# A transformer stack's beginning: first modulation by column halves, first projections between them

**Profile.** The page is one execution under the profiler, slowest core; times in us unless marked ns, Lnnn a source line. Parts: engine busy times, 40 slices in busy tenths (PEclk is TensorE's granted clock), DMA queues, the critical chain, the costliest instruction groups (busy, mean ns, idle before and its releaser), DMA issues.

```text
span 1098.5 us, 14738 instructions
## 1 busy us (share of the span) xinstructions
PE 1005.2 (92%) x5742; PEld 827.4 (75%) x5742; DVE 721.7 (66%) x1105; ACT 539.8 (49%) x859; POOL 60.4 (6%) x47
## 2 busy tenths in 40 slices
PE   4798798999999989999899999988999899988895
PEld 2484477989898866777798989866787777767784
DVE  2477658877776676555885554586455587884475
ACT  2355354654463154554454546345656476637472
POOL 0000000500000000000150000000000000110000
PEclk8798699999998889999999999999999899998998
DMA  9766446879896467332688865535343155540040
GB/s 329 281 209 224 150 144 209 274 264 332 304 327 245 144 236 267 118 114 77 198 286 246 244 192 176 196 109 179 119 143 123 49 192 178 183 157 20 30 153 38
DMA packets 105303, 204.85 MB, mean 186 GB/s; under 512 B 3834, under 2 KB 38100, under 8 KB 105236
## 3 DMA queue, kind: packets, MB, share of 16 engines
q1 hardware_dynamic: 102180, 193.25, 52.0%
q0 software_dynamic: 3056, 10.67, 3.6%
HBM read 202.76 MB, written 1.15 MB: 186 GB/s over the span
## 4 chain that ended last, share of the span: by engine, by line
PE 69%; DVE 17%; ACT 6%; DMA 4%; issue 4%; SPq 1%; DVEq 0%; ACTq 0%
PE bank L1545 13%; PE bank L1547 13%; PE bank L1546 13%; PE bank L1599 5%; PE bank L1600 5%; PE bank L1601 5%; DVE w_lo L1699 4%; PE bank L1658 4%; DMA raw<-in_ada_w 3%; PE bank L1620 3%; PE bank L1640 2%; ACT w_hi L1220 2%; PE bank L1448 1%; ACT probs L1400 1%; DMA raw<-in_mlp_w 1%
## 5 line engine op out<-in xcount | busy, mean ns | idle before, releaser
L1699 DVE TENSOR_TENSOR w_lo<-raw,w_hi 128x2048 fp32r<-128x2048 f32 (+2 forms) x134 | 309.4, 2317 | 163.0 <-ACT w_hi L1220 161.9
L1220 ACT ACTIVATE w_hi<-raw 128x2048 fp32r<-128x2048 f32 (+2 forms) x134 | 248.2, 1856 | 132.9 <-PE bank L1547 86.1
L1545 PE MATMUL bank<-w_lo,ht_hi 128*128 128x512 f32 (+1 forms) x544 | 220.8, 406 | 14.9 <-issue 4.0
L1547 PE MATMUL bank<-w_hi,ht_lo 128*128 128x512 f32 (+1 forms) x528 | 207.8, 394 | 0.0
L1546 PE MATMUL bank<-w_hi,ht_hi 128*128 128x512 f32 (+1 forms) x528 | 207.5, 393 | 0.0
L1545 PEld LDWEIGHTS bank<-w_lo,ht_hi 128*128 128x128 f32 x544 | 105.1, 193 | 42.0 <-issue 16.8
L1599 PE MATMUL bank<-ht_hi,w_lo 128*128 128x256 f32 x448 | 127.5, 285 | 1.3 <-DVE w_lo L1699 1.3
L1600 PE MATMUL bank<-ht_lo,w_hi 128*128 128x256 f32 x448 | 126.7, 283 | 0.0
L1601 PE MATMUL bank<-ht_hi,w_hi 128*128 128x256 f32 x448 | 126.7, 283 | 0.0
L1547 PEld LDWEIGHTS bank<-w_hi,ht_lo 128*128 128x128 f32 x528 | 101.4, 192 | 22.0
L1546 PEld LDWEIGHTS bank<-w_hi,ht_hi 128*128 128x128 f32 x528 | 102.2, 194 | 19.5 <-issue 0.2
(11 more groups left out here) (222 smaller groups left out, 1327.2 us busy)
## 6 DMA issues: line engine op xcount, KB each, us to landing
raw<-in_mlp_w SPq DMA_DIRECT2D x64, 1024.0 KB, 6.0
raw<-in_ada_w SPq DMA_DIRECT2D x48, 1024.0 KB, 5.1
raw<-in_a_w_in SPq DMA_DIRECT2D x16, 1024.0 KB, 5.3
raw<-in_c_w_in SPq DMA_DIRECT2D x12, 1024.0 KB, 5.5
raw<-in_b_w_in SPq DMA_DIRECT2D x10, 1024.0 KB, 5.0
raw<-in_ple_w_gate SPq DMA_DIRECT2D x8, 1024.0 KB, 5.0
raw<-in_ab_w_in SPq DMA_DIRECT2D x4, 1024.0 KB, 11.0
raw<-in_ab_w_out SPq DMA_DIRECT2D x4, 1024.0 KB, 5.2
```

Of the source, the lines that this page charges most:

```text
L1220: nc.scalar.activation(split_parts(n)[0], raw_tile(t), ACT.Copy).then_inc(high_done, 1)
L1545: nc.tensor.matmul(dst, a_hi[:, c, rows], lo[:, k, :], start=it["first"] and k == 0, stop=False)
L1547: mm = nc.tensor.matmul(dst, a_lo[:, c, rows], hi[:, k, :], start=False, stop=it["last"] and k == it["kc"] - 1)
L1699: nc.vector.tensor_tensor(lo, raw_tile(split[n]), hi.bitcast(F32), ALU.subtract).then_inc(low_done, 1)
```

**Starting point.**

| what | value |
|---|---|
| median of 3 runs | 1097.64 us |
| the profiled execution's time, and its span | 1100.35 us, 1098.5 us |
| TensorE busy over the span | 1005.2 us, 92% |
| VectorE and ScalarE busy over the span | 721.7 us and 539.8 us |
| 0 to 10 us: TensorE busy, moved | 0.00 us, 202 GB/s |
| 10 to 20 us: TensorE busy, granted clock, moved | 6.64 us, 0.93, 396 GB/s |
| 20 to 30 us: the same | 8.38 us, 0.55, 410 GB/s |
| 30 to 41.5 us: the same | 4.01 us, 0.75, 394 GB/s |
| 41.5 to 60 us: the same | 18.50 us, 0.88, 139 GB/s |
| 60 to 80 us: the same | 19.27 us, 1.00, 220 GB/s |
| 60 to 80 us: VectorE and ScalarE busy | 16.84 us and 10.75 us |

**Task.**

```python
def ada_modulation(c, w, b):
    m = jax.nn.silu(c) @ w + b          # w is 1024 x 3072
    shift, scale, gate = jnp.split(m[:, None, :], 3, axis=-1)
    return shift, scale, 1.0 + gate
...
h = x * (1.0 + scale) + shift           # x is 256 x 1024
y = mixer_ab(h, cos, sin, ...)
...
def mixer_ab(h, cos, sin, w_in, q_norm, w_uq, w_uiq, sinks, w_out):
    aq, ak, av, cq, bk, bv, bik, biw = _split_widths(h @ w_in, AB_WIDTHS)
    aq = apply_rope(aq.reshape(Bn, S, A_Q_HEADS, HEAD_DIM), cos, sin)
    ...
    cq = rms_norm(cq, q_norm)
    biq = apply_rope((cq @ w_uiq).reshape(Bn, S, B_IDX_HEADS, B_IDX_DIM), cos, sin)
```

**Patch.** The eight tiles of the first modulation are cut the other way: 512 rows by 512 columns, first half of shift and scale (four tiles), then the second half. Each half gets its own column sums, its own affine step (early_affine) and its own split of x. The second four tiles are loaded into tok, which holds nothing yet, so that they wait for no slot. The vectors come turned in one input, so that one transfer replaces seven and two transposes fall away. The first-depth tiles of low and aq run on TensorE between the products of the second half, each pass of 128 tokens by itself; keys go ahead of biq.

```diff
-    job("turn_vectors")
-    uses[1] -= 1
-    ada_tiles(4, 2)
-    columns(0, 0, (0,))
+    def early_product(part, half, k, bank):
+        w = R["ada_w"][0, 0].rearrange("(k p) n -> p k n", p=P)
+        a = part * D + 512 * half
+        tile(w[:, k:k + 4, a:a + 512], 4, 512, "product")
...
+    for part in range(2):
+        early_product(part, 0, 0, 2 + part)
+        early_product(part, 0, 4, 2 + part)
     early = [job("turn_early", (4 + 2 * half, 5 + 2 * half), src="x", a=4 * half, n=4, dst="ht", wait=0,
-                 affine=("affine", 0)) for half in range(2)]
+                 affine=("early", half + 1)) for half in range(2)]
     early = [{**it, "turned": True} for it in early]
+    early_columns(0, 0, 0)
+    early_columns(1, 0, 1)
+    split_rows("x", KD, "ht", 0, ("early", 1), turned=early, halves=(0,))
     add("first_split")
-    ada_tiles(4, 3)
-    columns(0, 1, (1,))
...
-    split_rows("x", KD, "ht", 0, ("affine", 0), turned=early)
-    add("rope_tables")
...
-    low(0)
-    low = low(1)
+    early_product(0, 1, 0, 2)
+    low(0, 0, ts=(0,))
+    early_product(0, 1, 4, 2)
+    low(0, 1, ts=(1,))
+    early_product(1, 1, 0, 3)
+    early_columns(0, 1, 4)
+    early_product(1, 1, 4, 3)
+    aq(0, 0, ts=(0,))
+    early_columns(1, 1, 5)
+    aq(0, 0, ts=(1,))
+    add("next_high", until=2)
+    split_rows("x", KD, "ht", 0, ("early", 2), turned=early, halves=(1,))
+    add("rope_tables")
+    low = low(1, 1)
...
-    aq(0)
+    aq = aq(1, 2)
     split_rows("cq", 2, "plt", cq_rows, ("vec", VEC_B["q_norm"]), halves=(0,), pairs=(4, 5))
-    aq = aq(1, 2)
...
-    biq = opened(R["ab_w_uiq"][0], 0, 512, 2, "plt", ("tok", 1792, 1.0, 512), (2, 3))(0, 2)
     keys(0, 2)
+    keys = keys(1, 2)
+    biq = opened(R["ab_w_uiq"][0], 0, 512, 2, "plt", ("tok", 1792, 1.0, 512), (2, 3))(0, 1)
...
-    given = [tiles[:4] + split[:1] + tiles[4:8] + split[1:2], 2]
+    given = [products[:4] + split[:1] + products[4:5] + split[1:2] + products[5:8] + split[2:3], 3]
...
             def vectors():
+                sp.dma_start(vec[:, :], R["vectors"]).then_inc(vec_in, 16)
                 sp.dma_start(consts[:, :], R["consts"][:, 0:N_KEPT]).then_inc(const_in, 16)
-                sp.dma_start(vec_rows[0:96, 0, :], ada_rows).then_inc(vec_in, 16)
...
-                if r == 2:
                     early()
-                if r == 5:
+                if r == 4:
                     sp.dma_start(x[:, :, :], R["x"][0].rearrange("(t p) d -> p t d", p=P)).then_inc(x_in, 16)
```

More of the change, by code:

```diff
@@ L73 @@
 _at = 0
-for _name, _n in (("ident", P), ("ones", 1), ("sel", 2), ("axcos", T * HD), ("axsin", T * HD), ("near", GRID),
+for _name, _n in (("ident", P), ("ones", 1), ("sel", 2), ("four", 1), ("axcos", T * HD), ("axsin", T * HD), ("near", GRID),
                   ("causal", P), ("window", P), ("invf", HD), ("sign", HD)):
@@ L100, in constants @@
     put("sel", np.stack([np.isin(np.arange(P), (32 * c, 64 + 32 * c)) for c in range(2)], 1))
+    put("four", np.isin(np.arange(P), (0, 32, 64, 96))[:, None])
     put("causal", np.where(col <= row, 0.0, -MASKED))
@@ L494, in x_rows, with early_columns @@
         split_rows("x", KD, "ht", 0, ("vec", gain), halves=(half,))
-    job("turn_vectors")
-    uses[1] -= 1
-    ada_tiles(4, 2)
-    columns(0, 0, (0,))
+    tick("ada", 8)
+    def early_product(part, half, k, bank):
+        w = R["ada_w"][0, 0].rearrange("(k p) n -> p k n", p=P)
+        a = part * D + 512 * half
+        tile(w[:, k:k + 4, a:a + 512], 4, 512, "product")
+        if k == 0:
+            early_bank[part, half] = banks((bank,))
+        early_rows[part, half] = add("early_product", n=tiles[-1]["n"], part=part, half=half, k=k, banks=early_bank[part, half])
+    def early_columns(part, half, bank):
+        add("early_columns", part=part, half=half, first=half == part == 0, after=evicted(early_rows[part, half]), banks=banks((bank,)),
+            job=tick("job"))
+    early_bank, early_rows = {}, {}
+    for part in range(2):
+        early_product(part, 0, 0, 2 + part)
+        early_product(part, 0, 4, 2 + part)
     early = [job("turn_early", (4 + 2 * half, 5 + 2 * half), src="x", a=4 * half, n=4, dst="ht", wait=0,
-                 affine=("affine", 0)) for half in range(2)]
+                 affine=("early", half + 1)) for half in range(2)]
     early = [{**it, "turned": True} for it in early]
+    early_columns(0, 0, 0)
+    early_columns(1, 0, 1)
+    split_rows("x", KD, "ht", 0, ("early", 1), turned=early, halves=(0,))
     add("first_split")
-    ada_tiles(4, 3)
-    columns(0, 1, (1,))
     w = R["ab_w_in"][0]
-    split_rows("x", KD, "ht", 0, ("affine", 0), turned=early)
-    add("rope_tables")
     low = opened(w, 512, 512, KD, "ht", ("tok", 512, 1.0, 512), (0, 1))
@@ L519, in make_plan @@
     ak_rows = count["rows"]
-    aq(0)
+    aq = aq(1, 2)
     split_rows("cq", 2, "plt", cq_rows, ("vec", VEC_B["q_norm"]), halves=(0,), pairs=(4, 5))
-    aq = aq(1, 2)
     add("rope", what=[(0, 8, None, HD)], rows=rows(), after=evicted(aq))
     aq_rows = count["rows"]
-    biq = opened(R["ab_w_uiq"][0], 0, 512, 2, "plt", ("tok", 1792, 1.0, 512), (2, 3))(0, 2)
     keys(0, 2)
+    keys = keys(1, 2)
+    biq = opened(R["ab_w_uiq"][0], 0, 512, 2, "plt", ("tok", 1792, 1.0, 512), (2, 3))(0, 1)
     aq_turned = turn_all([2304, 2432], 4, evicted(low), ak_rows, (6,)) + turn_all([0, 128, 256, 384], 0, evicted(aq), aq_rows, (4, 5))
-    keys = keys(1, 1)
     add("rope", what=[(1792, 8, None, HD)], rows=rows(), after=evicted(biq))
@@ L821, in make_plan @@
     split = [t for t in tiles if t["kind"] == "split"]
-    given = [tiles[:4] + split[:1] + tiles[4:8] + split[1:2], 2]
-    for t in tiles[8:]:
+    products = [t for t in tiles if t["kind"] == "product"]
+    for i, t in enumerate(products[4:8]):
+        t["apart"] = i
+    given = [products[:4] + split[:1] + products[4:5] + split[1:2] + products[5:8] + split[2:3], 3]
+    for t in tiles:
+        if t in products[:8]:
+            continue
         if t["kind"] != "split":
@@ L841, in make_plan @@
     for t in order:
+        if "apart" in t:
+            t["slot"], t["full"], t["old"] = RAW_SLOTS + t["apart"], 16, None
+            continue
         slot = min(range(RAW_SLOTS), key=lambda i: (held[i]["turn"] if held[i] else -1, i))
@@ L921, in block_kernel @@
         rpb_in_rows = over(probs_t, 0, "rpb_in_rows", [16, 7, 31])
-        vec_rows = over(qkt, 4 * D, "vec_rows", [P, 2, P])
         early_consts = over(qkt, 8 * D, "early_consts", [P, N_CONST - N_KEPT])
@@ L937, in block_kernel @@
         bank = [ctx.enter_context(nc.psum_tensor(f"bank{b}", [P, 512], F32)) for b in range(8)]
-        raw_in = [sem(f"raw_in{i}") for i in range(RAW_SLOTS)]
+        raw_in = [sem(f"raw_in{i}") for i in range(RAW_SLOTS + 4)]
         const_in = sem("const_in")
@@ L970, in block_kernel @@
         silu_ready = sem("silu_ready")
+        early_affine = sem("early_affine")
         affine_ready = sem("affine_ready")
@@ L1001, in raw_tile @@
         def raw_tile(t):
+            if "apart" in t:
+                return tok[:, t["apart"] // 2, TILE * (t["apart"] % 2):TILE * (t["apart"] % 2 + 1)]
             return raw[:, t["slot"], 0:t["kc"] * t["cols"]]
@@ L1070, in _ @@
         def _(sp):
-            ada_rows = R["ada_b"].rearrange("l s (j p) -> (l s j) p", p=P)
-            ln_rows = [R[n].rearrange("l s (j p) -> (l s j) p", p=P) for n in ("ln_g", "ln_b")]
             def vectors():
+                sp.dma_start(vec[:, :], R["vectors"]).then_inc(vec_in, 16)
                 sp.dma_start(consts[:, :], R["consts"][:, 0:N_KEPT]).then_inc(const_in, 16)
-                sp.dma_start(vec_rows[0:96, 0, :], ada_rows).then_inc(vec_in, 16)
[L1077 to L1081, removed]
             def early():
@@ L1151, in _ @@
                 else:
-                    pool.wait_ge(product_done, 8)
+                    pool.wait_ge(product_done, 9)
                     gate_bias(0)
@@ L1228, in _ @@
             squared = [0]
-            act.wait_ge(bank_free[0], 1)
+            act.wait_ge(vec_in, 16)
             nc.scalar.activation(cs[:, 1, :], vec[:, VEC_A["c"]:VEC_A["c"] + KD], ACT.Tanh, scale=0.5).then_inc(tanh_ready, 1)
@@ L1258, in _ @@
                     hi = parts(it)[0][:, it["a"]:it["a"] + m, :]
-                    if it["affine"] and it["affine"][0] == "affine":
-                        act.wait_ge(affine_ready, it["affine"][1] + 1)
+                    if it["affine"] and it["affine"][0] == "early":
+                        act.wait_ge(early_affine, it["affine"][1])
                     for c in range(m):
@@ L1265, in _ @@
                             ins = nc.scalar.activation(dst, ps, ACT.Copy)
-                        elif it["affine"][0] == "affine":
-                            ins = nc.scalar.activation(dst, ps, ACT.Identity, scale=aff[:, it["affine"][1], 0, k:k + 1],
-                                                       bias=aff[:, it["affine"][1], 1, k:k + 1])
```

(69 more changed lines are left out.)

**Estimate beforehand.** Bound first by the weight stream, then by TensorE. Low and aq were to end near 55 us instead of 66, with 2 us taken back, so about 9 us carried to the end: 1088.5 us, range 1083 to 1096.

**Effect.** Slower: a run takes 0.77% more time than it did.

The changed kernel takes 1105.78 us, the median of 20 runs (1096.89 to 1110.99), against 1096.61 us for the kernel before (20 runs, 1092.86 to 1101.94). The ratio is 1.0077 with a 95% interval of 1.0055 to 1.0099: it is slower by about 8 us (the medians lie 9.2 us apart), where 9 us less was forecast. The profiled execution took 1107.18 us, with a span of 1105.3 us.

What follows compares the result with a forecast made beforehand.

Steps and rivals of the forecast that it cites:

- The last modulation tile lands near 33 us: In the weight stream: closing the hole gives some 2.5 us, one more projection tile ahead costs about as much.
- The hole between 6 and 9 us: Gap in the weight stream while seven small transfers are issued; closing it was to give some 2.5 us.
- The first projection starts near 27 us: Tiles and x in by about 18 us, then transposes 3.7, column sums about 2, affine and split about 4 us.
- Half of the 96 wide matmuls run for free ahead of the second half: On TensorE, 48 matmuls of low and aq run before the second half is needed: 11 us fast, 20 us slow.
- Low and aq end near 55 us: Second half split at about 43 us, 48 matmuls left taking 11 us; end near 55 us, before near 66.
- Gaps and VectorE together take back 2 us: Gaps around small products and sums, and VectorE, busy 16.8 of 20 us from 60 to 80, cost 2 us.
- What is won or lost at the beginning is carried to the end: About 9 us of early gain reaches the kernel's end, since the following chain is in series.
- The way to the other side: Interleaved matmuls wait for transfers tile by tile, TensorE stays at 0.43 us, keys delay index scores: 1104 us; slower 0.07.

**Why the prediction was wrong.**

It forecast 1088.5 us, with a gain of 9 us from TensorE work moved into the wait for the modulation. The kernel took 1105.78 us and lost about 8.

The step that failed is the one that let half of the projections' matmuls run for nothing ahead of the second half of the modulation. The main cause of the loss is this interleaving: the passes of low and aq (the first two projections) that stand between the second half's products in TensorE's program order. With these passes put back behind the products, and low ahead of aq as before, the kernel took 1096.70 us, ratio 1.0005 (0.9978 to 1.0033) to the kernel before, with all other parts of the change left in. The interleaving has two parts that act together. The products wait behind passes that start late, so the second half's affine step comes at 51.90 us instead of 44.00, TensorE idles 3.69 us, and it starts again at the slow spacing. And aq overtakes low, so the low-rank norm comes late, after VectorE has been idle for 6.87 us, and the split of the keys' weights then falls due together with it. With the products alone put ahead of all passes the kernel took 1102.24 us (ratio 1.0072), and with aq alone put back behind low 1106.45 us (1.0117). A third thing sizes the loss: the passes start late because the first weight tile is split late. With that split alone put back early the kernel took 1101.41 us (1.0033), about half of the loss. With the passes behind the products it stays late and costs nothing.

- **The last modulation tile lands near 33 us: wrong.** With the second half's products free to run as their tiles landed, the last one started at 38.06 us, having waited for its tile; in the kernel before it was 33.97 us. The hole between 6 and 9 us, whose closing was to pay for the extra tile in front, stayed (166 and 101 GB/s). The hole had been put down to seven small transfers, which were in fact issued from 1.74 to 5.07 us in the kernel before, ahead of it; fewer were issued, and the hole remained. What makes it is open. A candidate is what stayed: in the hole the packets of three loads issued by GpSimd take 57% (before) and 53% (after) of the DMA engines' time for under 0.1 MB.
- **The first projection starts near 27 us: wrong by 8.4 us, and this term failed first.** It started at 35.39 us. The transposes of x began at 21.81 us and not at 18. The sums of the first half took 3.4 us where 2 was forecast: they were taken as half the size of the earlier ones, but a half part takes 8 matmuls in the trace as a whole part did before, since one now gives one column and not two, so two half parts take 16 at 0.21 us. The forecast had left out the split of the first weight tile, which the change moves behind the split of x: 1.89 us on ScalarE and 2.29 us on VectorE, and TensorE waits for it from the end of the split of x at 32.16 us. (The forecast's own terms, 18, 3.7, 2 and 4, add up to 27.7 us.) With this split put back ahead, the first matmul started at 32.22 us and the kernel took 1101.41 us, 4.4 us less.
- **Half of the 96 wide matmuls run for free ahead of the second half: wrong, and the step that turned a gain into a loss.** They do run there, but not for free. They delay the second half, which was forecast for 43 us and was split at 54.9 us. With the products ahead of the passes its affine step came at 44.00 us, which puts the split near 47 us. The forecast had added the passes to the wait for the transfers as if the products ran beside them, though both run on one TensorE in program order.
- **Low and aq end near 55 us: wrong.** aq's last eviction started at 70.56 us, against 66.11 us before. Some 3.0 us of products and 1.8 us of sums now stand behind the first projection matmul; the forecast had only gaps around them, as a part of 2 us. Nor did it see the wait of 3.69 us, or the 1.4 us of slow matmuls behind it.
- **Gaps and VectorE together take back 2 us: too small, and for another reason.** On VectorE's side it wasn't VectorE's load but its order: it had 12.40 us of work from 60 to 80 us, against 16.84 us before, and TensorE still waited 2.35 us for it there, after 3.69 us of waiting for it ahead of 57.97 us.
- **What is won or lost at the beginning is carried to the end: right in kind.** The delay was 10.7 us at the first score reduction, 9.3 us at the top-k mask and about 8 us in the time.
- **The way to the other side: named in part.** The interleaved passes did hold the work up and the slow spacing did return, for seven wide matmuls and for about 3.4 us of the keys'. But the passes waited for weight splits and for the second half's activations rather than tile by tile for transfers, and keys ahead of biq was no part of it: with that order undone the kernel took 1107.95 us. That the 1104 us named for this way lies close to the 1105.78 us measured is therefore luck.

What stays open: with both parts of the interleaving undone the top-k mask was still 3.2 us later than in the kernel before, and the times show no difference. The interval allows up to 3.6 us. Nor does the mask rank the runs: with the first weight split early, with the products alone ahead and with aq alone behind low it came at 127.53, 127.10 and 127.84 us, and the ratios were 1.0033, 1.0072 and 1.0117. Each mask is from one execution, and executions of one kernel spread widely (1096.89 to 1110.99 us for the changed kernel), so how much each part costs by itself is known only roughly.

**What to carry to other kernels.**

When work is moved into a wait on an engine that runs in program order, ask what stands behind it in that order: here the last product of the modulation stood behind 24 filler matmuls and its sum behind 36, and all the rest needed both. Before counting a stage as startable, list everything its first instruction needs, the split of its weights as well as its activations, and on which engine and in which place of the order each is made: with the first weight tile split ahead of the activations the same kernel took 4.4 us less. And don't let a filler overtake the operation from which the longest chain hangs, as aq overtook low here.

**What the runs showed of the hardware.**

The stretch from 20 to 41.5 us of the changed kernel has a granted clock of 1.00 in its row, and yet its wide projection matmuls, from 35.39 us on after 4.87 us of idle TensorE, stand 0.43 us apart, which is 512 columns at 1.2 GHz (512 / 1.2 = 427 ns); later ones stand 0.23 us apart. In this one stretch the spacing and the granted clock disagree, so it is worth reading both. After the idle 3.69 us ahead of 57.97 us they agree: seven wide matmuls ran at about 0.43 us, with a granted clock of 0.51 from 57.97 to 61 us, and the next at 0.23 or 0.24. The Trainium skill, "TensorE: Matmul & The Clock Gate", section "Part 1: The HAM clock gate", says that the slow level is the default and that activity releases it; the spacing in this trace agrees, with 0.43 us after the idle time and 0.23 us later.

The hole in the stream at 6 to 9 us was in the trace before, with eight small transfers issued between the first two weight tiles, and in the trace of the changed kernel, with four. In both, the packets of GpSimd's queue take over half of the DMA engines' time there and move under 0.1 MB; no run takes these loads out.
